# Three output halves built together as their input chunks arrive, and value products of 64 columns, in a two-layer hybrid diffusion backbone

## The diff under test

A new helper `leading` takes three halves at once: both halves of the first unit and the first half of the second. It waits for the weights of both blocks and for the three banks, and then, for each chunk as it becomes ready, issues the nine matmuls of that chunk for the three halves. `first_units` calls it and then makes the fourth half with `features(..., skip=1)`. The six places use it. The number of matmuls does not change, only their order. The square sums between the output projections stay behind the same units.

The value products take the 64 columns of the head alone, and DVE reads columns 0 to 63 of the bank.

```diff
-                                                                bank[k % 2][:, 64 * (h % 2):64 * (h % 2) + 64],
+                                                                bank[k % 2][:, 0:64],
...
-            def features(n, u, k, cuts, rH, rL, ready=None):
+            def features(n, u, k, cuts, rH, rL, ready=None, skip=0):
...
                 for b, (c, k0, kn, lo) in enumerate(cuts):
+                    if b < skip:
+                        continue
...
+            def leading(parts, rH, rL, ready):
+
+                opened = []
+                for n, u, b, (c, k0, kn, lo) in parts:
+                    k, w = blocks[n][1:]
+                    if SHARED[n]:
+                        pe.wait_ge(*S("w_share").at(n + 1))
+                    else:
+                        pe.wait_ge(*S("w_split").at(n + 1))
+                    opened.append((slot(wH, n, k, w), slot(wL, n, k, w), begin(u, b)[:, lo:TOK]))
+                for kk in range(KC):
+                    pe.wait_ge(*ready(kk))
+                    if kk == cut_chunk(KC):
+                        pe.wait_ge(*S("w_split").at(max(part[0] for part in parts) + 1))
+                    for (n, u, b, (c, k0, kn, lo)), (H, L, dst) in zip(parts, opened):
+                        for m, (w_, r_) in enumerate(((H, rH), (H, rL), (L, rH))):
+                            ins = pe.matmul(dst, w_[:, kk, c:c + P], r_[:, kk, lo:TOK],
+                                            start=kk == 0 and m == 0, stop=kk == KC - 1 and m == 2)
+                        if kk == KC - 1:
+                            filled(ins, u, b)
+
+            def first_units(n, u, cuts0, cuts1, rH, rL, ready):
+
+                leading([(n, u, 0, cuts0[0]), (n, u, 1, cuts0[1]), (n + 1, u + 1, 0, cuts1[0])], rH, rL, ready)
+                features(n + 1, u + 1, KC, cuts1, rH, rL, skip=1)
...
-                features(n0, u0, KC, both(KC, t0), hH, hL, ready=lambda kk: low_ready(l, 0, kk))
-                features(n0 + 1, u0 + 1, KC, both(KC, 0), hH, hL)
+                first_units(n0, u0, both(KC, t0), both(KC, 0), hH, hL, lambda kk: low_ready(l, 0, kk))
...
-                                ins = pe.matmul(bank[k % 2][:, 0:P], s_pt[:, k % 2, c * P:c * P + P],
-                                                v_[:, c, (h // 2) * P:(h // 2) * P + P], start=c == 0, stop=c == nt_ - 1)
+                                ins = pe.matmul(bank[k % 2][:, 0:64], s_pt[:, k % 2, c * P:c * P + P],
+                                                v_[:, c, h * 64:h * 64 + 64], start=c == 0, stop=c == nt_ - 1)
...
-                for j in range(4):
-                    features(n0 + j, u0 + j, KC, both(KC, t0), hH, hL,
-                             ready=(lambda kk: S(f"mg{l}_low").at(kk + 1)) if j == 0 else None)
-                    if j:
-                        square_sums2(l, 1, t0, 2 * j - 2)
+                first_units(n0, u0, both(KC, t0), both(KC, t0), hH, hL, lambda kk: S(f"mg{l}_low").at(kk + 1))
+                square_sums2(l, 1, t0, 0)
+                for j in (2, 3):
+                    features(n0 + j, u0 + j, KC, both(KC, t0), hH, hL)
+                    square_sums2(l, 1, t0, 2 * j - 2)
...
-                        if j < 4:
-
-                            features(n, u, KC, both(KC, t0), hH, hL,
-                                     (lambda kk: low_ready(l, 1, kk)) if (i, j) == (0, 0) else None)
+                        if (i, j) == (0, 0):
+                            first_units(n, u, both(KC, t0), both(KC, t0), hH, hL, lambda kk: low_ready(l, 1, kk))
+                        elif (i, j) == (0, 1):
+                            continue
+                        elif j < 4:
+                            features(n, u, KC, both(KC, t0), hH, hL)
```

## The computation

```python
h  = rms_norm(x, g1) * (1 + sc1) + sh1          # modulated norm
p  = h @ w_in                                   # q, k, v, gates of three mixers
y  = (g_a * y_a + g_b * y_b + g_c * y_c) @ w_out    # merge, output projection
x  = x + gate1 * y
x  = x + gate2 * (square(relu((rms_norm(x, g2) * (1 + sc2) + sh2) @ w_ff1)) @ w_ff2)
o  = softmax(q k^T * scale) @ v                 # 8 heads of 64 columns, in two of the three mixers
```

## The kernel as it stood

| what | value |
|---|---|
| median of 3 runs | 1976.65 us (1976.39 to 1978.37) |
| the profiled execution | 1979.92 us, span 1977.8 us |
| busy PE / DVE / ACT / POOL | 1707.5 / 1032.7 / 835.3 / 674.6 us |
| matmuls | 9538, mean granted clock 0.939 |

### One profiled run, no edit

One profiled execution on the slowest core, in us unless ns is written; L12 is line 12 of the kernel. 1 busy time (PEld: TensorE's weight loads), 2 busy tenths in 40 slices (PEclk: granted clock), 3 DMA queues, 4 the chain that ended last, 5 costly groups with the idle time before them and its releaser, 6 DMA issues.

```text
span 1977.8 us, 24823 instructions
## 1 busy us (share of the span) xinstructions
PE 1707.5 (86%) x9538; PEld 1437.1 (73%) x9538; DVE 1032.7 (52%) x1851; ACT 835.3 (42%) x1474; POOL 674.6 (34%) x420
## 2 busy tenths in 40 slices
PE   3487798999987898889999998979798878869998
PEld 2376576986666666658888886868796666769998
DVE  6797753135424444445868774234235245446565
ACT  3214465434354542243223234257544365335443
POOL 1323332440123300144545553433452343023442
PEclk8789898999998999999999999889899889989999
DMA  6354311320022403214354653122241123144553
GB/s 247 149 217 189 105 38 43 118 86 22 22 64 77 131 24 111 108 43 159 121 187 158 256 215 139 59 83 73 74 130 64 55 92 117 60 165 149 181 183 128
DMA packets 66216, 229.58 MB, mean 116 GB/s; under 512 B 18465, under 2 KB 22707, under 8 KB 52531
## 3 DMA queue, kind: packets, MB, share of 16 engines
q1 hardware_dynamic: 59664, 211.57, 30.6%
q10 hardware_dynamic: 6435, 16.43, 2.2%
HBM read 216.45 MB, written 11.53 MB: 115 GB/s over the span
## 4 chain that ended last, share of the span: by engine, by line
PE 67%; DVE 15%; ACT 9%; issue 4%; POOL 2%; DMA 2%; ACTq 1%; DVEq 0%; SPq 0%
PE bank L1612 34%; PE bank L1668 8%; PE bank L1624 6%; PE bank L1915 4%; DVE acc L1104 3%; PE bank L1797 3%; DVE mjunk L1101 3%; PE bank L1894 3%; PE bank L1901 2%; PE bank L1650 2%; ACT wH L723 2%; DMA raw<-in_p_out 1%; DVE arena L1132 1%; POOL hL L610 1%; PE bank L1855 1%
## 5 line engine op out<-in xcount | busy, mean ns | idle before, releaser
L723 ACT ACTIVATE wH<-raw 128x768 fp32r<-128x768 f32 (+7 forms) x396 | 296.8, 806 | 593.6 <-PE bank L1612 385.1
L592 POOL TENSOR_TENSOR wL<-raw,wH 128x1280 fp32r<-128x1280 f32 (+4 forms) x146 | 306.8, 2101 | 674.3 <-ACT wH L723 674.3
L594 POOL TENSOR_TENSOR wL<-raw,wH 128x768 fp32r<-128x768 f32 (+3 forms) x198 | 316.6, 1599 | 395.3 <-ACT wH L723 395.3
L1612 PE MATMUL bank<-hH,wH 128*128 128x512 f32 (+1 forms) x848 | 301.5, 356 | 83.4 <-DVE hL L1141 34.4
L1612 PE MATMUL bank<-hL,wH 128*128 128x512 f32 (+1 forms) x848 | 296.7, 350 | 0.0
L1612 PE MATMUL bank<-hH,wL 128*128 128x512 f32 (+1 forms) x848 | 296.1, 349 | 0.0
L1612 PEld LDWEIGHTS bank<-hH,wH 128*128 128x128 f32 x848 | 167.3, 197 | 111.9 <-issue 60.5
L1612 PE MATMUL bank<-oH,wH 128*128 128x512 f32 (+1 forms) x576 | 196.4, 341 | 6.9 <-DVE wL L1086 5.0
L1612 PE MATMUL bank<-oL,wH 128*128 128x512 f32 (+1 forms) x576 | 195.6, 340 | 0.0
L1612 PE MATMUL bank<-oH,wL 128*128 128x512 f32 (+1 forms) x576 | 195.5, 339 | 0.0
L1612 PEld LDWEIGHTS bank<-hH,wL 128*128 128x128 f32 x848 | 167.6, 198 | 19.1
(11 more groups left out here) (212 smaller groups left out, 3244.2 us busy)
## 6 DMA issues: line engine op xcount, KB each, us to landing
raw<-in_p_ff SPq DMA_DIRECT2D x64, 1024.0 KB, 4.8
acc<-in_p_mod SPq DMA_DIRECT2D x48, 1024.0 KB, 5.5
raw<-in_p_ml SPq DMA_DIRECT2D x12, 1024.0 KB, 6.8
raw<-in_p_na SPq DMA_DIRECT2D x12, 1024.0 KB, 5.3
raw<-in_p_mgc SPq DMA_DIRECT2D x16, 512.0 KB, 4.0
raw<-in_p_mga SPq DMA_DIRECT2D x16, 512.0 KB, 3.5
raw<-in_p_mgb SPq DMA_DIRECT2D x16, 512.0 KB, 3.4
raw<-in_p_out SPq DMA_DIRECT2D x8, 1024.0 KB, 7.3
```

Of the source, the lines that this page charges most:

```text
L592: pool.tensor_tensor(l_[:, 0:cut], r_[:, 0:cut], h_[:, 0:cut].bitcast(F32), ALU.subtract)
L594: pool.tensor_tensor(l_[:, cut:k * w], r_[:, cut:k * w], h_[:, cut:k * w].bitcast(F32), ALU.subtract)\
L723: act.activation(flat(wH, n)[:, part], flat(raw, n)[:, part], ACT.Copy)\
L1612: ins = pe.matmul(dst, w_[:, kk, c:c + P], r_[:, kk, lo:TOK], start=kk == k0 and m == 0, stop=kk == k0 + kn - 1 and m == 2)
```

## Measured

New time over old: 0.9922, so faster.

The changed kernel takes 1961.66 us in the median of 4 runs (1960.64 to 1964.36), the kernel before 1977.51 on the same chip (1976.39 to 1978.91): ratio 0.9922, 95% interval 0.9904 to 0.9940. That is 15.9 us less; 17.3 were forecast. The profiled execution of the changed kernel is its slowest run, 1964.36 us, span 1962.3.

The account below looks back on a forecast made before the run. The prediction took PE, 67% of the chain that ended last, to bound the kernel. Its terms, 3.8 + 7.3 + 1.3 - 0.4 + 5.3 = 17.3 us, off a median of 1976.65, gave 1959.3, range 1945 to 1969.

Parts of the forecast that it names:

- MLP start, layer 0: First MLP units of layer 0: joined halves end 5.0 us earlier, a new 1.2 wait for third-block weights, net 3.8.
- projection, layer 1: First projection of layer 1: joined halves end 7.5 us earlier, less a 0.25 wait for third-block weights, net 7.3.
- MLP start, layer 1: First MLP units of layer 1: joined halves end 1.5 us earlier, less 0.2 for the weights, net 1.3.
- projection, layer 0: First projection of layer 0: DVE's banks fill late, delaying its vector products, a loss of 0.4 us (0 to 2.7).
- output projections: Output projections of both layers: PE waits only for chunk 0, so joining changes the order only; gain nothing.
- value products: Attention loops: pace stays at 0.111 us, set by the load; last result 0.055 earlier in 96 items, 5.3 in all.
- my upper end of 5.5: MLP start of layer 1: the clock was to rise 2.7 to 5.5 us after PE's work began at 1781.69.
- The joins alone: Rival for the attention step: PE's stream ends it, so the earlier value result is worth nothing; 1964.6 us, chance 0.14.
- Half pace: Rival for the value products: passes follow at half the pace, 52 us go in all, 1925; chance 0.08.
- Handed back: Rival at the third block's weights: more POOL and DVE traffic, waits grow by 2.4 in three places; 1966.4, chance 0.10.
- Slower: Rival in the 256-key attention tiles: the clock drops as PE works less, +32 us, 1991; chance 0.05.
- No effect: Rival at the joined places: chunks arrive too late, joined halves end no earlier; about 1976 us, chance 0.03.

Follow-up runs that it names:

- the kernel before again: The unchanged kernel run once more for a second profile of its layer 1 mLSTM loop: 1977.46 us.
- joins alone: The changed kernel with its value products and DVE's read back at 128 columns, the six joined places kept: 1962.96 us, ratio 0.9913 to the kernel before.
- the changed kernel again: The changed kernel, nothing altered, run once more on the same chip as three later variants: 1962.85 us, ratio 0.9924 to the kernel before.
- the run with loads of 64: The changed kernel with value products loading 64 columns of the probabilities instead of 128, half of the queries' outputs left out: 1940.94 us, one run.

## Afterwards

### Why the prediction was right, and where its steps were not

**The sum came out in part by luck.** The foreseen terms measured 14.8 together where 17.3 was forecast, a stage that was not in the sum won 4.7, and other stretches lost 3.9; the three nearly cancel. The forecast's terms and what the traces show for each:

| term | predicted | measured |
|---|---|---|
| MLP start, layer 0 | 3.8 (5.0 - 1.2) | 2.3 (3.5 - 1.14) |
| projection, layer 1 | 7.3 (7.5 - 0.25) | 7.5 (7.8 - 0.28) |
| MLP start, layer 1 | 1.3 (1.5 - 0.2) | 0.1 (0.8 - 0.7) |
| projection, layer 0 | -0.4 | 0.4 |
| output projections | 0 | 0 |
| value products | 5.3 | 4.5 |
| mLSTM loop, layer 1 | not there | 4.7 |

The rows add to 19.5; the two profiled executions differ by 15.6. The other 3.9 is the balance of stretches that ran at another clock: lost are 1.4 behind the first attention loop, 0.45 around the output projection of layer 0, 0.7 at the third loop, 1.0 early in the fourth, 1.1 behind it, and 0.7 in small pieces; won is 1.5 behind the third loop. How much of that is the change's isn't settled: early in the fourth loop and behind it the kernel before again lost 1.6 and 0.5 against its own first profile.

**MLP start, layer 0: mis-sized.** The joined halves end at 883.15, or 884.6 on before's clock (+1.43), where I took 883.0. The step that failed is "I take 883.0, because PE will have been at work from 864.13". The first six matmuls were still at the full clock (0.23 apart), so chunk 0's nine were done by 865.5, PE sat idle for 1.18, and the clock, which had fallen at 864.1 with PE at work, rose only at 870.9. That is 4.0 after chunk 1, where before it took 2.7. The low stretch was as long as before, 6.8 us (864.4 to 871.2 there, 864.1 to 870.9 here): the earlier work didn't shorten it. In the joins alone it lasted 3.4, and the place won 4.0 net, near the 3.8 forecast; in the nine other profiles with this join it won 2.2 to 3.7. Chunk 1 came when I said (866.91 + 1.43 = 868.34). The new wait was sized right, 1.14 for 1.2.

**Projection, layer 1: right.** The joined end is 1247.9 on before's clock (1244.27 + 3.62), forecast 1248.2, and the wait for the third block 1250.00 - (1244.27 + 5.45) = 0.28. The stretch at the low clock there (length, PE busy and number of matmuls, granted clock, DMA share, GB/s), before and then in the changed kernel:

```profile
1233.05:1250.12 17.07, 10.95 (x44) 0.50 0.08 33
```

```profile
1229.29:1236.12 6.83, 5.01 (x18) 0.50 0.23 96
```

It lasted 17.1 us in all four profiles with the old order and 6.8 or 10.2 in all ten with the new one, and the place won 6.7 to 7.5 in these ten. What I left out is the loop behind it: the experiments with and without this join show the other 4.7 to go with it, with the reservation made there.

**MLP start, layer 1: mis-sized.** The clock rose at 1772.0, 5.8 after PE began, just past my upper end of 5.5, so 27 matmuls were cold (at the low clock). The joined end is 1792.9 on before's clock, 0.8 better instead of 1.5. Here too the low stretch was as long as before:

```profile
1779.18:1786.01 6.83, 3.94 (x15) 0.50 0.45 154
```

```profile
1765.18:1772.01 6.83, 5.75 (x27) 0.50 0.44 149
```

It lasted 6.8 us in all fourteen profiles, and what the place won went with where it lay: 0.65 to 0.85 in the four profiles with this join where it ended 4.0 to 4.5 after PE began, 0.05 to 0.2 in the six where it ended 5.5 to 5.9 after. Of the 0.8, 0.7 went back in waits for DVE's share of the weights, which was named but priced too low. DVE's timeline in the changed kernel:

```profile
1778.99 1.49 DVE L1086 TENSOR_TENSOR wL<-raw,wH 128x1280 fp32r<-128x1280 f32 x1 [0.67 <-ACT wH L723]
1780.40 2.07 DVE L1546 TENSOR_TENSOR arena<-arena 128x256 f32<-128x256 f32 x1
...
1785.19 1.48 DVE L1086 TENSOR_TENSOR wL<-raw,wH 128x1280 fp32r<-128x1280 f32 x1
```

The third block's share is done at 1780.48, when PE wants it at 1777.48 + 24 x 0.12 = 1780.36; the fourth's at 1786.67, when PE, itself late, wants it about 1786.4; ahead of it one of DVE's L1546, 0.42 for the others around it, took 2.07. With the restarts that is 0.5 of the 0.7; I can't place the rest.

**Projection, layer 0.** DVE's first vector product starts at 92.81, inside the 92.6 to 93.2 forecast, but the loss of 0.4 didn't follow: ACT's instructions near 167 stand 0.46 earlier. Two executions differ by up to 2 us in the first 60, so this term can't be told from nothing.

**Value products: the mechanism held.** The pace stayed at 0.111, and the last result comes earlier: from the first to the last value product the four loops take 87.1, 85.9, 47.4 and 46.7 us with 128 columns (joins alone) and 85.7, 84.3, 46.6 and 45.9 with 64. That is 4.5 in 96 items, 0.047 each for the 0.055 taken. By itself the edit shows in the time, 3.7 less, with the reservation made there. On top of the joins it wasn't seen: the changed kernel again (0.9924) stands 2.2 us above the joins alone (0.9913), with some 4 either way, so at most 2 of the 4.5 is left. The low clock behind the loop explains 1.4 of that where it occurs; the remainder stays open.

The Trainium skill, "TensorE: Matmul & The Clock Gate", section "LDWEIGHTS (loading the stationary operand)", says that a load takes its columns divided by 1.2; for 64 and 128 columns that makes an estimate of 53 and 107 ns. The runs agree, with 0.057 and 0.111 us from one load to the next.

**The rivals.** *The joins alone*: half right; false for the loop, true within the error for the whole kernel. *Half pace*: wrong at loads of 128, and the run with loads of 64 shows why. *Handed back*: the waits stayed at 0.3 to 1.1 and didn't grow by 2.4. *Slower*: the clock was 1.00 in the 256-key tiles; what was lost lay behind the loops. *No effect*: refuted by the layer 1 projection.

### What to carry to other kernels

Where an input arrives chunk by chunk, give PE enough work for each chunk that the next is there when it ends; the largest win here was where the gaps had gone with a long stretch at the low clock (17.1 us, then 6.8), and it went on in the stage behind. Before narrowing the moving side, compare its time with the weight load's: below the load only the last result comes earlier. Where one part's gain vanishes beside another's, undo each by itself, and profile the kernel before twice, before calling a difference of some microseconds an effect.

### What the runs showed of the hardware

The clock of a stage can go with work ahead of it. The mLSTM loop, with the same 382 matmuls, took 80.84, 80.91 and 80.93 us at 0.91 in three profiles with the old order of the layer 1 projection, 78.60 at 0.94 in a fourth, and 75.8 to 77.6 at 0.95 or 0.96 in all ten with the new order. And the clock fell while PE was at work: at 864.1, 1.4 us after PE had begun again behind an idle stretch of 4.03.
